# Expert weights loaded in whole-row pieces: two 8 KB runs in each partition in place of 2 KB and 4 KB rows

## The chip, the cores and the metric

The kernel runs on one core of one Trainium2 chip. The metric is the device time of one execution in microseconds (us): 1532.76 us, the median of three runs (1532.17 to 1534.82).

## What is computed

One hybrid decoder layer on 256 tokens of 1024 channels, in float32. Three token mixers (dilated attention, a recurrent mixer, cross-attention) run in parallel and are merged by gates. Then comes a feed-forward with 32 experts, of which each token uses 4. The expert part is what the change touches:

```python
def expert_block(args):
    tok, e = args
    u = x_pad[tok] @ w1[e] + b1[e]                 # w1[e]: 1024 x 2048, float32
    glu = jnp.minimum(u[:, :D_FF], SWIGLU_LIMIT)
    lin = jnp.clip(u[:, D_FF:], -SWIGLU_LIMIT, SWIGLU_LIMIT)
    act = glu * jax.nn.sigmoid(SWIGLU_ALPHA * glu) * (lin + 1.0)
    return act @ w2[e] + b2[e]                     # w2[e]: 1024 x 1024, float32
```

Its input is `rms_norm(x, norm_ffn)`: each row of x divided by its root mean square, times the gain `norm_ffn`.

## The kernel before

The mixers take the first third of the time. The expert part then serves all 32 experts one after the other. For each expert up to 64 tokens (`CAP`) are gathered by a product with a 0/1 matrix, passed through w1, the clamped SwiGLU and w2, and scattered back to x.

**Weights.** An expert has 8 MB of w1 and 4 MB of w2. They come in six pieces of 2 MB (`PIECES`): w1 as four column blocks of 512 columns (piece s holds, for each of the eight blocks of 128 rows, a strip of 512 floats, that is 2 KB), w2 as two pieces of four row blocks each (a whole row is 4 KB). A partition of a w1 piece thus receives eight runs of 2 KB, a partition of a w2 piece four runs of 4 KB. SyncE issues all these transfers in order (`load_piece`, line 1736 in the profile). Eight slots of SBUF hold them (`SLOTS`); the six pieces of expert 0 and the first two of expert 1 are loaded ahead of the expert part, in the order 0, 1, 2, 4, 5, 7, 3, 6. After that a piece is issued when the piece eight places ahead of it has been used by TensorE (`piece_used`, `reached(sp, "slot_used...")`), so piece number m goes to slot m mod 8.

**TensorE, one expert** (`expert` in the tensor block). The two halves of w1's output go to two PSUM banks: U0 (glu) and U1 (lin). The array is used as two column halves, LO and HI, which take 64 tokens each, with two products running side by side. First U0: eight row blocks, LO from piece 0 and HI from piece 1; then U1 from pieces 2 and 3 (line 834). So pieces 0 and 1 come free together after half of the w1 products, and 2 and 3 together at the end. Then: `scatter` of the previous expert (line 813), `turn_u(0)`, which transposes glu (line 820), `gather` for the next expert (line 801), a transpose of the gates (line 846), `turn_u(1)`, another `scatter`, and the w2 products (line 857), which wait for `act_ready`.

**ScalarE** copies U0 and U1 from PSUM to SBUF (`usb`, line 1359 through the helper `copy`), U0 when piece 1 has been used, U1 when piece 3 has been used. **VectorE** adds the biases, clamps and multiplies (lines 1298 to 1312), multiplies the gathered tokens by the gain `norm_ffn` (line 1269), and adds the scattered results to x (line 1276).

Experts 0 to 3 are written out; the other 28 run in a loop of groups of four. Below, pieces and experts are numbered from 0.

**Ahead of the expert part.** SyncE loads the small tables b1, b2, the router's weights and its bias (semaphore `late_landed`), waits for the last gate products, and issues the first eight pieces. VectorE computes `xn = x * rstd` (line 1244) in two instructions, copies b1 (line 1246), and ranks the tokens of each expert (`choose`, line 1204 on).

Of the kernel before, what the change touches and what calls it, by code (L numbers as in the profile page):

```python
# [40 lines left out]
P = 128  # L41
# [107 lines left out]
GROUP = 4  # L149
TURNS = GROUP * PIECES // SLOTS  # L150
QUADS = E // GROUP


def build(nc, A, out):
    ctx = ExitStack()
    with ctx:
# [5 lines left out]
        def S(name):  # L162

            if name not in sems:
                sems[name] = ctx.enter_context(nc.semaphore(name))
            return sems[name]
# [47 lines left out]
        def vcol(name, i=0, n=1):  # L214
            a = ROWS[name][0]
            return vecT[:, a + i:a + i + n]
# [5 lines left out]
        def each(ap, n):  # L222

            return ap.unsqueeze(2).to_broadcast([ap.shape[0], ap.shape[1], n])
# [93 lines left out]
        def piece(eng, g, j, s):  # L318

            i = piece_slot(j, s)  # L320
            eng.wait_ge(S(f"slot_landed{i}"), 16 * piece_no(g, j, s) + 16)
            return slots[i]

        def piece_used(ins, j, s):
            ins.then_inc(S(f"slot_used{piece_slot(j, s)}"), 1)

        def products(eng, g, j, s):

            reached(eng, f"slot_used{piece_slot(j, s)}", piece_no(g, j, s) + 1)
# [62 lines left out]
        lin, actT = EA[:, 5, 0:W], EA[:, 5, W:2 * W]  # L392
        ysb = EA[:, 6, 0:W]
        usb = A1[:, 0, :]
        hnT = A1[:, 0:2, :].rearrange("p a (b t) -> p (a b) t", t=T)
        XG, U0, U1, TU, YB, C0, C1, GB = banks
        LO, HI = slice(0, CAP), slice(CAP, 2 * CAP)
# [5 lines left out]
        def _(pe):  # L403
# [357 lines left out]
            def logits(t):  # L761
                for half in range(2):
                    drained(pe, "nT", t, half)
                pe.wait_ge(S("late_landed"), 16 * 5)
                bank = claim("rl", t)
                for kc in range(KC):
                    ins = mm(bank[:, 0:E], hnT[:, kc, t * P:(t + 1) * P], rw[:, kc, :], start=(kc == 0), stop=(kc == KC - 1))
                done(ins, "rl")
# [9 lines left out]


            bank = claim("b1")  # L780
            for q in range(4):
                ins = nc.tensor.transpose(bank[:, q * P:(q + 1) * P], b1raw[:, q * P:(q + 1) * P], ident)
            done(ins, "b1")
            turn_x(NT - 1)
            logits(NT - 1)
# [37 lines left out]
            def expert(g, j, n):  # L823

                k = GROUP * g + j


                pe.wait_ge(S("xg_evac"), n + 1)
                reached(pe, "act_ready", k)
                for i, bank in enumerate((U0, U1)):  # L830
                    w = [piece(pe, g, j, 2 * i + h) for h in range(2)]
                    for kc in range(KC):
                        for h, s in enumerate((LO, HI)):
                            ins = mm(bank[s, :], xgT[:, kc, :], w[h][:, kc * W:(kc + 1) * W],  # L834
                                     start=(kc == 0), stop=(kc == KC - 1))
                            if kc == KC - 1:
                                piece_used(ins, j, 2 * i + h)
                scatter(n, 0)
                pe.wait_ge(S("u_evac"), 2 * k + 1)
                turn_u(0)  # L840

                pe.wait_ge(S("Gw_ready"), k + 1)
                pe.wait_ge(S("gt_evac"), n + 1)
                gather(n + 1)
                for t in range(NT):
                    ins = nc.tensor.transpose(GB[:, t * P:(t + 1) * P], Gw[:, t, :], ident)
                ins.then_inc(S("gt_filled"), 1)
                pe.wait_ge(S("u_evac"), 2 * k + 2)
                turn_u(1)
                scatter(n, 1)  # L850
                pe.wait_ge(S("act_ready"), k + 1)
                for s in range(2):
                    w = piece(pe, g, j, 4 + s)
                    for c in range(4):

                        for half, hs in enumerate((LO, HI)):
                            ins = mm(YB[hs, :], actT[:, (2 * c + s) * CAP:(2 * c + s + 1) * CAP],  # L857
                                     w[:, c * D + half * W:c * D + (half + 1) * W],
                                     start=(s + c == 0), stop=(s + c == 4))
                    piece_used(ins, j, 4 + s)  # L860
# [27 lines left out]
        def _(dve):  # L888
# [9 lines left out]
            def drain(ins, kind):  # L898
                ins.then_inc(Drained(kind), 1)
# [296 lines left out]

            def choose(t):

                dve.wait_ge(S("late_landed"), 16 * 5)
                dve.wait_ge(S("zero_ready"), 1)  # L1200
                dve.wait_ge(S("rstd_ready"), NORMS.index(("ffn", t)) + 1)
                ps = filled(dve, "rl", t)
                top = small[:, t, :]
                drain(stt(lgt[:, t, :], ps[:, 0:E], rst[:, 4 + t:5 + t], rbias, ALU.mult, ALU.add), "rl")
                drained(dve, "rl", t)
                link(v.max(top, lgt[:, t, :]))

                link(ts(sel[:, t, :], lgt[:, t, :], top[:, 3:4], None, ALU.is_gt))
                ts(eqs[:, t, :], lgt[:, t, :], top[:, 3:4], None, ALU.is_equal)
                link(v.tensor_reduce(flag[:, t:t + 1], sel[:, t, :], AX, ALU.add))  # L1210
                ts(flag[:, 2 + t:3 + t], flag[:, t:t + 1], -1.0, float(TOPK), ALU.mult, ALU.add)
                link(v.tensor_tensor_scan(cnt[:, t, :], eqs[:, t, :], zer, 0.0, ALU.add, ALU.add))
                link(ts(tie[:, t, :], cnt[:, t, :], flag[:, 2 + t:3 + t], None, ALU.is_le))
                link(tt(tie[:, t, :], tie[:, t, :], eqs[:, t, :], ALU.mult))
                tt(sel[:, t, :], sel[:, t, :], tie[:, t, :], ALU.add).then_inc(S("sel_ready"), 1)
                ts(top[:, 7:8], top[:, 0:1], -1.0, None, ALU.mult).then_inc(S("top_ready"), 1)
# [24 lines left out]
            for t in range(NT):  # L1241
                dve.wait_ge(S("rstd_ready"), NORMS.index(("ffn", t)) + 1)
                drained(dve, "wo", t, 1)
                ts(xn[:, t, :], x[:, t, :], rst[:, 4 + t:5 + t], None, ALU.mult).then_inc(S("xn_ready"), 1)
            ps = filled(dve, "b1")
            drain(v.tensor_copy(b1T, ps[:, :]), "b1")
            choose(NT - 1)
            for t in range(NT):
                ps = filled(dve, "rk", t)
# [16 lines left out]

            def gathered(n):
                dve.wait_ge(S("xg_filled"), n + 1)
                tt(xgT, XG[:, :].rearrange("p (k c) -> p k c", c=CAP), each(vcol("norm_ffn", 0, KC), CAP),
                   ALU.mult).then_inc(S("xg_evac"), 1)  # L1270

            def add_back(q, t):
                for half in range(2):
# [78 lines left out]
        def _(act):  # L1352
# [216 lines left out]
            def expert(g, j, n):  # L1569
                k = GROUP * g + j  # L1570
                for i, bank in enumerate((U0, U1)):

                    products(act, g, j, 2 * i + 1)
                    reached(act, "tu_filled", 2 * k)
                    copy(usb[:, i * W:(i + 1) * W], bank[:, :]).then_inc(S("u_evac"), 1)
                act.wait_ge(S("glu_ready"), k + 1)
                a.activation(sig, glu, ACT.Sigmoid, scale=ALPHA).then_inc(S("sig_ready"), 1)
                act.wait_ge(S("gt_filled"), k + 1)
                act.wait_ge(S("c_filled"), 4 * n + 4)
                copy(GTw, GB[:, 0:T]).then_inc(S("gt_evac"), 1)  # L1580
                products(act, g, j, 5)
                copy(ysb, YB[:, :]).then_inc(S("y_evac"), 1)
# [127 lines left out]
        def _(sp):  # L1710
# [17 lines left out]

            def load_piece(e, g, j, s):
                i = piece_slot(j, s)  # L1730
                w1 = A["exp_w1"][0, bass.ds(e, 1), :, :].rearrange("o (k p) n -> p (o k) n", p=P)
                w2 = A["exp_w2"][0, bass.ds(e, 1), :, :].rearrange("o (k p) n -> p (o k) n", p=P)

                reached(sp, f"slot_used{i}", piece_no(g, j, s))
                src, n = (w1[:, :, s * W:(s + 1) * W], W) if s < 4 else (w2[:, 4 * (s - 4):4 * (s - 3), :], D)
                sp.dma_start(slots[i].rearrange("p (k n) -> p k n", n=n), src).then_inc(S(f"slot_landed{i}"), 16)  # L1736

            def load_wo(half):
                if half == 0:
# [33 lines left out]
            sp.wait_ge(S("zero_ready"), 1)  # L1773
            for half, s in enumerate((0, CAP)):
                sp.dma_start(ysb[s:s + E, :], A["exp_b2"][0, :, half * W:(half + 1) * W]).then_inc(S("late_landed"), 16)
            sp.dma_start(b1raw.rearrange("p (q f) -> p q f", f=P),
                         A["exp_b1"][0].rearrange("e (c f) -> (e c) f", f=P).rearrange("(q p) f -> p q f", p=P)).then_inc(S("late_landed"), 16)
            sp.dma_start(rw, A["router_w"][0].rearrange("(k p) e -> p k e", p=P)).then_inc(S("late_landed"), 16)
            sp.dma_start(rbias, A["router_b"].to_broadcast([P, E])).then_inc(S("late_landed"), 16)

# [81 lines left out]
```

## Time and profile before

| what | value |
|---|---|
| median of three runs | 1532.76 us (1532.17 to 1534.82) |
| profiled execution: span from first to last instruction | 1529.5 us |
| profiled execution: its own time | listed only as the span; the median of the runs lies 3.3 us above it |
| TensorE busy, share of the span | 1382.3 us, 90% |
| VectorE busy | 505.3 us, 33% |
| ScalarE busy | 286.7 us, 19% |
| DMA moved | 464.75 MB in 208885 packets, mean 304 GB/s |
| one expert piece (2048 KB), issue to landing, median | 19.7 us |

The profile lists where engines are busy, the chain of work that ended last, and which wait is ended by what. SPq is the queue of SyncE, which only issues transfers; when its instruction lasts long, the queue of the DMA engines is full. A busy share of TensorE is no measure of its load by itself, since its instructions are pipelined.

### The profile page before, as it was taken

How to read it: one execution, taken by the hardware profiler on the slowest of the kernel's cores; microseconds unless marked ns; L12 is line 12 of the kernel's file. 1: busy time of each engine (PE TensorE's matmuls, PEld its weight loads, DVE VectorE, ACT ScalarE, POOL GpSimd, SP SyncE). 2: the span in 40 equal slices, each digit the busy share in tenths (PEclk: the TensorE clock that was granted, in tenths of full speed). 3: DMA queues.
4: the chain of work that ended last, by engine and by line, in shares of the span. 5: the costliest groups of instructions: out<-in, count | busy, mean ns of one | idle time of the engine just before them, and what ended most of it. 6: DMA issues, size and time to landing. Idle time of an engine off the chain costs nothing.

```text
span 1529.5 us, 21369 instructions
## 1 busy us (share of the span) xinstructions
PE 1382.3 (90%) x8777; PEld 788.7 (52%) x8777; DVE 505.3 (33%) x928; ACT 286.7 (19%) x585; POOL 70.2 (5%) x115
## 2 busy tenths in 40 slices
PE   5998998988999899999898888989899899998996
PEld 5857987877994533433343333433334333343332
DVE  5565454556632321231123111222112221122212
ACT  4544244434421100101010000100001001010000
POOL 0111131311000000000000000000000000000000
PEclk9999999999999799999999999999999999999999
DMA  8341352413369699999999999999999999999993
GB/s 271 111 138 58 110 172 78 139 57 111 111 219 374 229 396 393 393 392 394 397 394 393 393 394 397 394 393 393 394 397 394 393 393 394 396 394 393 393 394 126
DMA packets 208885, 464.75 MB, mean 304 GB/s; under 512 B 5662, under 2 KB 26360, under 8 KB 208696
## 3 DMA queue, kind: packets, MB, share of 16 engines
q1 hardware_dynamic: 207300, 461.95, 81.6%
q10 hardware_dynamic: 1524, 1.93, 0.4%
q8 instruction: 44, 0.72, 0.2%
q14 instruction: 17, 0.14, 0.0%
HBM read 462.82 MB, written 1.05 MB: 303 GB/s over the span
## 4 chain that ended last, share of the span: by engine, by line
SPq 52%; PE 36%; DVE 5%; issue 2%; DMA 2%; ACT 1%; POOL 1%; ACTq 0%; DVEq 0%; POOLq 0%
SPq L1736 52%; PE bank L834 5%; PE bank L548 4%; PE bank L857 3%; PE bank L736 3%; PE bank L446 2%; PE bank L447 2%; PE bank L448 2%; PE bank L461 2%; PE bank L463 2%; PE bank L801 2%; PE bank L462 2%; PE bank L748 2%; DMA ring<-in_exp_w 1%; PE bank L500 1%
## 5 line engine op out<-in xcount | busy, mean ns | idle before, releaser
L834 PE MATMUL bank<-ring,EA 128*64 128x512 f32 x1536 | 347.5, 607 | 22.9 <-DMA ring<-in_exp_w 22.6
L1276 DVE TENSOR_TENSOR x<-x,bank 128x512 f32<-128x512 f32 x132 | 84.5, 682 | 681.7 <-PE bank L813 681.7
L834 PEld LDWEIGHTS bank<-ring,EA 128*64 128x64 f32 x1536 | 119.0, 140 | 246.6 <-issue 245.7
L857 PE MATMUL bank<-ring,EA 128*64 128x512 f32 x768 | 180.2, 624 | 44.5 <-DVE EA L1312 44.5
L857 PEld LDWEIGHTS bank<-ring,EA 128*64 128x64 f32 x768 | 55.8, 143 | 167.6 <-issue 122.6
L1359 ACT ACTIVATE A<-bank 128x512 f32<-128x512 f32 x90 | 52.4, 598 | 470.7 <-PE bank L834 447.9
L908 DVE TENSOR_TENSOR w_lo<-ring,w_hi 128x1024 fp32r<-128x1024 f32 x78 | 96.9, 1251 | 94.5 <-ACT w_hi L1359 94.4
L801 PE MATMUL bank<-EA,xn 128*128 128x64 f32 x1056 | 124.9, 278 | 1.1 <-DVE EA L1236 1.1
L801 PEld LDWEIGHTS bank<-EA,xn 128*128 128x128 f32 x1056 | 123.8, 196 | 1.2 <-issue 1.2
L834 PE MATMUL bank<-A,EA 128*64 128x512 f32 x256 | 114.3, 600 | 6.8 <-DMA PY<-in_exp_w 6.8
L834 PE MATMUL bank<-PY,EA 128*64 128x512 f32 x256 | 114.5, 601 | 0.0
L1359 ACT ACTIVATE EA<-bank 128x512 f32<-128x512 f32 (+1 forms) x75 | 36.6, 492 | 388.1 <-PE bank L857 286.0
L1359 ACT ACTIVATE w_hi<-ring 128x1024 fp32r<-128x1024 f32 x78 | 81.7, 1056 | 109.4 <-PE bank L463 67.6
L446 PE MATMUL bank<-h_hi,w_hi 128*128 128x256 f32 x304 | 91.3, 300 | 4.4 <-DVE w_lo L908 4.4
L448 PE MATMUL bank<-h_hi,w_lo 128*128 128x256 f32 x304 | 87.0, 286 | 0.0
L447 PE MATMUL bank<-h_lo,w_hi 128*128 128x256 f32 x304 | 86.9, 286 | 0.0
L834 PEld LDWEIGHTS bank<-A,EA 128*64 128x64 f32 x256 | 35.0, 138 | 80.4 <-issue 80.4
L813 PE MATMUL bank<-EA 64*128 64x512 f32 x264 | 74.5, 641 | 2.1 <-DVE x L1276 1.4
L1298 DVE TENSOR_TENSOR EA<-bank,EA 128x512 f32<-128x512 f32 x64 | 44.0, 688 | 80.8 <-PE bank L820 80.8
L461 PE MATMUL bank<-w_hi,h_hi 128*128 128x512 f32 x160 | 63.7, 398 | 0.0
L463 PE MATMUL bank<-w_hi,h_lo 128*128 128x512 f32 x160 | 62.4, 390 | 0.0
L462 PE MATMUL bank<-w_lo,h_hi 128*128 128x512 f32 x160 | 62.3, 390 | 0.0
(253 smaller groups left out, 1447.2 us busy)
## 6 DMA issues: line engine op xcount, KB each, us to landing
ring<-in_exp_w SPq DMA_DIRECT2D x144, 2048.0 KB, 19.7
PY<-in_exp_w SPq DMA_DIRECT2D x24, 2048.0 KB, 19.5
A<-in_exp_w SPq DMA_DIRECT2D x24, 2048.0 KB, 21.0
ring<-in_w_in SPq DMA_DIRECT2D x39, 1024.0 KB, 5.4
ring<-in_w_branch SPq DMA_DIRECT2D x6, 1024.0 KB, 5.4
ring<-in_w_mem_kv SPq DMA_DIRECT2D x4, 1024.0 KB, 5.2
A<-in_w_out SPq DMA_DIRECT2D x1, 2048.0 KB, 8.1
ring<-in_w_out SPq DMA_DIRECT2D x1, 2048.0 KB, 8.2
```

The lines of the kernel that those rows point to most:

```text
L446: mm(bank[:, 0:T], hi[:, kc, :], h_hi[:, kc, :], start=(kc == 0), stop=False)
L447: mm(bank[:, 0:T], hi[:, kc, :], h_lo[:, kc, :], start=False, stop=False)
L448: ins = mm(bank[:, 0:T], lo[:, kc, :], h_hi[:, kc, :], start=False, stop=(kc == KC - 1))
L461: mm(bank[:, :], h_hi[:, kc, ts_], hi[:, k, :], start=(kc == 0), stop=False)
L462: mm(bank[:, :], h_hi[:, kc, ts_], lo[:, k, :], start=False, stop=False)
L463: ins = mm(bank[:, :], h_lo[:, kc, ts_], hi[:, k, :], start=False, stop=(kc == KC - 1))
L801: ins = mm(XG[:, kc * CAP:(kc + 1) * CAP], xn[:, t, kc * P:(kc + 1) * P], G[:, t, :], start=(t == 0), stop=(t == NT - 1))
L834: ins = mm(bank[s, :], xgT[:, kc, :], w[h][:, kc * W:(kc + 1) * W], start=(kc == 0), stop=(kc == KC - 1))
L857: ins = mm(YB[hs, :], actT[:, (2 * c + s) * CAP:(2 * c + s + 1) * CAP], w[:, c * D + half * W:c * D + (half + 1) * W], start=(s + c == 0), ...
L908: tt(part_quarter(w_lo, q), raw_quarter(dve, q), part_quarter(w_hi, q).bitcast(F32), ALU.subtract).then_inc(S("w_lo_ready"), 1)
L1359: return a.activation(o, i, ACT.Copy)
L1736: sp.dma_start(slots[i].rearrange("p (k n) -> p k n", n=n), src).then_inc(S(f"slot_landed{i}"), 16)
```

## The change

w1 is no longer cut into column blocks but into row blocks: a piece holds 2 x 128 whole rows, 8 KB each, so a partition receives two runs of 8 KB. For w2 a partition receives neighbouring rows 2p and 2p + 1 of a block of 256, again two runs of 8 KB. Size, number and order of the pieces stay.

Since a w1 piece now holds two row blocks of all columns, TensorE goes through the pieces in the outer loop and through U0 and U1 in the inner one. Each piece comes free after a quarter of the w1 products; U0 is complete one pair of products ahead of U1, and a new semaphore `u0_filled` tells ScalarE so. Rows of w2 are now interleaved by two, so the channels of u are permuted to match: ScalarE's copies read PSUM with a step of two, and b1 is loaded, transposed and copied in the same order. The gain `norm_ffn` moves from the gathered tokens of each expert to `xn` once: it is loaded to all partitions (a sixth late transfer of 512 KB ahead of the router's weights), the two instructions that make `xn` become multiplications with a tensor operand, and `gathered` becomes a plain copy.

```diff
@@ build
+RUN1 = 1
+RUN2 = 2
+        ffn_gain = EA[:, 7, :]
@@ tensor: logits
-                pe.wait_ge(S("late_landed"), 16 * 5)
+                pe.wait_ge(S("late_landed"), 16 * 6)
@@ tensor: b1
-            for q in range(4):
-                ins = nc.tensor.transpose(bank[:, q * P:(q + 1) * P], b1raw[:, q * P:(q + 1) * P], ident)
+            turned_b1 = b1raw.rearrange("r (q p j) -> r q j p", j=RUN2, p=P)
+            for q in range(4 // RUN2):
+                for i in range(RUN2):
+                    c = q * RUN2 + i
+                    ins = nc.tensor.transpose(bank[:, c * P:(c + 1) * P], turned_b1[:, q, i, :], ident)
@@ tensor: expert
-                for i, bank in enumerate((U0, U1)):
-                    w = [piece(pe, g, j, 2 * i + h) for h in range(2)]
-                    for kc in range(KC):
-                        for h, s in enumerate((LO, HI)):
-                            ins = mm(bank[s, :], xgT[:, kc, :], w[h][:, kc * W:(kc + 1) * W],
-                                     start=(kc == 0), stop=(kc == KC - 1))
-                            if kc == KC - 1:
-                                piece_used(ins, j, 2 * i + h)
+                for s in range(4):
+                    w = piece(pe, g, j, s)
+                    for row in range(2):
+                        kc = 2 * s + row
+                        for i, bank in enumerate((U0, U1)):
+                            for h, hs in enumerate((LO, HI)):
+                                c = 2 * i + h
+                                ins = mm(bank[hs, :], xgT[:, kc, :], w[:, row * 2 * D + c * W:row * 2 * D + (c + 1) * W],
+                                         start=(kc == 0), stop=(kc == KC - 1))
+                            if kc == KC - 1 and i == 0:
+                                ins.then_inc(S("u0_filled"), 1)
+                    piece_used(ins, j, s)
@@ vector: choose
-                dve.wait_ge(S("late_landed"), 16 * 5)
+                dve.wait_ge(S("late_landed"), 16 * 6)
@@ vector: xn and b1
-                ts(xn[:, t, :], x[:, t, :], rst[:, 4 + t:5 + t], None, ALU.mult).then_inc(S("xn_ready"), 1)
+                dve.wait_ge(S("late_landed"), 16 * 6)
+                for j in range(RUN1):
+                    def by_run(row):
+                        return row.rearrange("q (k p j) -> q k j p", j=RUN1, p=P)[:, :, j, :]
+                    ins = stt(xn[:, t, :].rearrange("q (k j p) -> q k j p", j=RUN1, p=P)[:, :, j, :], by_run(x[:, t, :]),
+                              rst[:, 4 + t:5 + t], by_run(ffn_gain), ALU.mult, ALU.mult)
+                ins.then_inc(S("xn_ready"), 1)
-            drain(v.tensor_copy(b1T, ps[:, :]), "b1")
+            drain(v.tensor_copy(b1T.rearrange("p (q r j) -> p q j r", j=RUN2, r=P),
+                                ps[:, :].rearrange("p (q j r) -> p q j r", j=RUN2, r=P)), "b1")
@@ vector: gathered
-                tt(xgT, XG[:, :].rearrange("p (k c) -> p k c", c=CAP), each(vcol("norm_ffn", 0, KC), CAP),
-                   ALU.mult).then_inc(S("xg_evac"), 1)
+                v.tensor_copy(xgT, XG[:, :].rearrange("p (k c) -> p k c", c=CAP)).then_inc(S("xg_evac"), 1)
@@ scalar: expert
-                    products(act, g, j, 2 * i + 1)
+                    if i == 0:
+                        act.wait_ge(S("u0_filled"), k + 1)
+                    else:
+                        products(act, g, j, 3)
-                    copy(usb[:, i * W:(i + 1) * W], bank[:, :]).then_inc(S("u_evac"), 1)
+                    copy(usb[:, i * W:(i + 1) * W].rearrange("q (k j p) -> q k j p", j=RUN2, p=P),
+                         bank[:, :].rearrange("q (k p j) -> q k j p", j=RUN2, p=P)).then_inc(S("u_evac"), 1)
@@ sync: load_piece and late loads
-                w1 = A["exp_w1"][0, bass.ds(e, 1), :, :].rearrange("o (k p) n -> p (o k) n", p=P)
-                w2 = A["exp_w2"][0, bass.ds(e, 1), :, :].rearrange("o (k p) n -> p (o k) n", p=P)
+                w1 = A["exp_w1"][0, bass.ds(e, 1), :, :].rearrange("o (k p j) n -> p (o k) (j n)", p=P, j=RUN1)
+                w2 = A["exp_w2"][0, bass.ds(e, 1), :, :].rearrange("o (k p j) n -> p (o k) (j n)", p=P, j=RUN2)
-                src, n = (w1[:, :, s * W:(s + 1) * W], W) if s < 4 else (w2[:, 4 * (s - 4):4 * (s - 3), :], D)
-                sp.dma_start(slots[i].rearrange("p (k n) -> p k n", n=n), src).then_inc(S(f"slot_landed{i}"), 16)
+                runs = 2 // RUN1 if s < 4 else 4 // RUN2
+                src = w1[:, runs * s:runs * (s + 1), :] if s < 4 else w2[:, runs * (s - 4):runs * (s - 3), :]
+                sp.dma_start(slots[i].rearrange("p (k n) -> p k n", k=runs), src).then_inc(S(f"slot_landed{i}"), 16)
-            sp.dma_start(b1raw.rearrange("p (q f) -> p q f", f=P),
-                         A["exp_b1"][0].rearrange("e (c f) -> (e c) f", f=P).rearrange("(q p) f -> p q f", p=P)).then_inc(S("late_landed"), 16)
+            sp.dma_start(b1raw.rearrange("p (q f) -> p q f", f=P * RUN2),
+                         A["exp_b1"][0].rearrange("e (c f) -> (e c) f", f=P * RUN2).rearrange("(q p) f -> p q f", p=P)).then_inc(S("late_landed"), 16)
+            sp.dma_start(ffn_gain, A["norm_ffn"].to_broadcast([P, D])).then_inc(S("late_landed"), 16)
```

## Rows read from the trace of the kernel before

**Rows 1.** The page, GB/s in 40 equal slices of the span.

```profile
GB/s 271 111 138 58 110 172 78 139 57 111 111 219 374 229 396 393 393 392 394 397 394 393 393 394 397 394 393 393 394 397 394 393 393 394 396 394 393 393 394 126
```

**Rows 2.** Chain that ended last, in order of time: start us, us, what; eight experts apart.

```profile
786.99 8.83 SPq L1736
...
1042.38 8.83 SPq L1736
```

**Rows 3.** Windows of the expert part: us, each engine's busy us, PEclk, DMA share, GB/s.

```profile
541.48:757.00 215.52, 201.21 (x1056) 86.74 (x1052) 52.16 (x105) 20.82 (x37) 0.00 (x0) 1.00 1.04 393
757.00:1486.00 729.00, 660.43 (x3336) 288.44 (x3338) 171.41 (x345) 63.90 (x114) 0.00 (x0) 0.97 1.04 394
```

**Rows 4.** Timeline of TensorE: start us, us, engine line op tiles xcount [idle before <-releaser].

```profile
643.35 1.13 PE L813 MATMUL bank<-EA 64*128 64x512 f32 x4
...
672.92 1.13 PE L813 MATMUL bank<-EA 64*128 64x512 f32 x4
...
681.73 7.09 PE L857 MATMUL bank<-ring,EA 128*64 128x512 f32 x32 [1.86 <-DVE EA L1312]
...
806.62 8.78 PE L857 MATMUL bank<-ring,EA 128*64 128x512 f32 x32 [1.86 <-DVE EA L1312]
...
1493.10 7.09 PE L834 MATMUL bank<-ring,EA 128*64 128x512 f32 x32 [2.03 <-DMA ring<-in_exp_w]
1500.12 1.13 PE L813 MATMUL bank<-EA 64*128 64x512 f32 x4
```

**Rows 5.** DMA of 466 to 474 us, w1 pieces alone: packets, MB, share of 16 engines.

```profile
DMA packets 1542, 3.09 MB, mean 387 GB/s; under 512 B 31, under 2 KB 31, under 8 KB 1542
```

**Rows 6.** DMA of 480 to 487 us, w2 pieces alone.

```profile
DMA packets 719, 2.87 MB, mean 410 GB/s; under 512 B 17, under 2 KB 17, under 8 KB 719
```

**Rows 7.** DMA of 10 to 11.5 us: q10 loads rows of 8256 B.

```profile
DMA packets 340, 0.63 MB, mean 419 GB/s; under 512 B 1, under 2 KB 301, under 8 KB 301
...
q10 hardware_dynamic: 39, 0.32, 54.7%
```

**Rows 8.** DMA of 10 to 11 us, the same load.

```profile
q10 hardware_dynamic: 18, 0.15, 39.2%
```

**Rows 9.** Timeline of SyncE's queue, the first expert's reloads.

```profile
519.20 22.86 SPq L1736 DMA_DIRECT2D ring<-in_exp_w  x6
```

**Rows 10.** Windows of 2 us, columns as in Rows 3.

```profile
507.00:509.00 2.00, 2.00 (x12) 2.00 (x11) 0.00 (x0) 0.00 (x0) 0.00 (x0) 0.50 0.00 0
...
521.00:523.00 2.00, 2.00 (x12) 0.69 (x10) 0.00 (x0) 0.00 (x0) 0.00 (x0) 1.00 0.95 351
```

**Rows 11.** Timeline of TensorE, ScalarE and SyncE's queue, experts 0 and 1.

```profile
510.99 15.05 PE L834 MATMUL bank<-ring,EA 128*64 128x512 f32 x64 [0.36 <-DVE EA L1269]
...
534.57 7.09 PE L857 MATMUL bank<-ring,EA 128*64 128x512 f32 x32 [1.64 <-DVE EA L1312]
...
538.26 3.80 SPq L1736 DMA_DIRECT2D ring<-in_exp_w  x2
...
555.32 1.13 PE L813 MATMUL bank<-EA 64*128 64x512 f32 x4
555.46 0.60 ACT L1359 ACTIVATE A<-bank 128x512 f32<-128x512 f32 x1 [6.27 <-PE bank L834]
556.38 0.66 PE L820 MATMUL bank<-const,A 128*128 128x128 f32 x4
```

**Rows 12.** Timeline of VectorE ahead of the experts.

```profile
450.64 1.22 DVE L908 TENSOR_TENSOR w_lo<-ring,w_hi 128x1024 fp32r<-128x1024 f32 x1
...
495.15 1.41 DVE L1244 TENSOR_SCALAR xn<-x,rst 128x1024 f32<-128x1024 f32 x2
496.47 0.68 DVE L1246 COPY EA<-bank 128x512 f32<-128x512 f32 x1
498.30 0.25 DVE L1204 SCALAR_TENSOR_TENSOR EA<-bank,rst,EA 128x32 f32<-128x32 f32 x1 [1.15 <-PE bank L767]
...
510.24 0.69 DVE L1269 TENSOR_TENSOR EA<-bank,vecT 128x512 f32<-128x512 f32 x1 [4.18 <-PE bank L801]
```

## The prediction

> **What bounds the kernel now.** I read the slices first: from the slice at about 535 us to the end the DMA moves 393 to 397 GB/s without a break, while before that it stands mostly under half of it [rows 1]. The chain of waits runs back through SyncE's queue, whose only work is issuing expert pieces, and repeats itself exactly after eight experts: 1042.38 - 786.99 = 255.39, so 31.92 us for one expert [rows 2]. For 12 MB (12.58 million bytes) that is 394 GB/s: the transfers are the bound. How far behind is TensorE? It is busy 90% in the windows, but the number to take is its own period where it did not yet wait for data: from 643.35 to 672.92, 29.57 us [rows 4]. Eight pieces lie in SBUF when the expert part starts, and this store is eaten up by 2.3 to 2.6 us per expert, so the first seven experts run at TensorE's pace and the rest at the DMA's. The last expert still waits for a w1 piece before its second half (at 1493.10) [rows 4]. So a faster transfer is worth at most about 2.35 us per expert, and then TensorE is late next.
>
> **The rate of 8 KB runs.** A stretch with w1 pieces alone moves 387 GB/s [rows 5], one with w2 pieces alone 410 GB/s [rows 6]. A piece has 2,097,152 bytes: 5.42 us in 2 KB packets, 5.115 us in 4 KB packets. Check: 4 x 5.42 + 2 x 5.115 = 31.91 against 31.92. Each of 16 engines has 64 packets of a w1 piece and 32 of a w2 piece: 84.7 ns for 2 KB and 159.8 ns for 4 KB. So 2 KB more cost 75.1 ns, and each packet some 9.6 ns on top. By this line an 8 KB packet takes 159.8 + 150.2 = 310 ns, a piece (16 packets per engine) 4.96 us, an expert 29.76 us (423 GB/s). Do rows of 8 KB stay whole? The load of the constants has rows of 8256 B, and 39 packets of q10 carry 0.32 MB: they do. Their time is the other end: 54.7% of 16 x 1.5 us over 39 is 337 ns [rows 7], and 39.2% of 16 x 1 us over 18 is 348 ns [rows 8], but beside 300 small packets of another queue on the same engines, which lengthens each. Scaled to 8192 B: 334 and 346 ns. I take 310 ns, since 2 KB and 4 KB packets of the same queue and the same stream lie on the line; the ends are 310 and 346 ns, with 320 ns (two 4 KB packets, nothing gained over w2's rate) the nearest row between.
>
> The Trainium skill, "DMA: Bandwidth & Descriptors" (Specifications), puts line rate at transfers of 512 B and more. By that 2 KB runs would lose nothing and the rate would stay; 387 against 410 GB/s in this trace speaks against it, and what it would make of the time is the third rival below.
>
> **TensorE's part of the expert.** The products of w1 are the same 32, with the same 64 records, in another order; 16 pairs take 13.7 us, so a piece now takes four pairs, 3.43 us. I cost the order at nothing: the w2 products already take both halves from one piece, 7.09 us for eight pairs, the same as eight pairs of w1 (L857 and L834) [rows 4]. New is that U0 is complete only one pair (0.86 us) before U1. U1's copy starts at 555.46 and lasts 0.60 [rows 11], so U0's would start at about 554.6 and end at 555.2; `turn_u(0)` starts at 556.38, behind the scatter. 1.2 us of cover, twice what a copy takes: even a copy of double length by the step of two in PSUM ends at 555.8 in time, and U1's copy then ends at 557.0, before `turn_u(1)`, which stands behind the gather. Beyond that the cost would be 1 us of TensorE for each us. Behind these copies on ScalarE waits only the sigmoid, which waits for VectorE anyway. `gathered` as a copy takes 0.68 (the copy of b1, same shape and also from PSUM [rows 12]) where it took 0.69: nothing.
>
> **Ahead of the experts.** Two products with a tensor operand of 128x1024 at 1.22 us each (the nearest row, L908) in place of 1.41 us for both: +1.0 us. Behind them VectorE copies b1 and then sits idle 1.15 us for the router's product [rows 12], so this is just covered; without the cover it would be 1 us once. Their new wait for the late loads costs nothing: the first `choose`, earlier on VectorE, has waited for the same semaphore. The sixth late transfer is 512 KB in rows of 4 KB, 1.3 us at 410 GB/s, on SyncE's queue ahead of the router's table; SyncE then waits for the last gate products before the first expert piece, and TensorE needs the router's table only tens of us later. At most 1.3 us of DMA, and the first eight pieces are in before 507 us, where the DMA moves nothing [rows 10], 4 us ahead of the expert part at 510.99. Nothing.
>
> **What the earlier release gives.** The reloads begin with slot 0. It came free at 519.20 [rows 9] and data flowed 2.0 us later: the window from 521 shows 351 GB/s, a stretch full but for its first 0.2 us [rows 10]. Now slot 0 is free three pieces before the end of the first products: 510.99 + 15.05 - 3 x 3.43 = 515.8. Pieces 8 to 11 then follow each other from 517.8 to 537.6. But piece 12 goes to slot 4, which is used only at 538.26 [rows 11], so the DMA stands still for some 2.6 us: most of the start won is lost, and piece 12 is in at 538.26 + 2.0 + 4.96 = 545.2. From there no slot holds the stream up (piece 18 may start at 569.5 and its turn is at 570).
>
> **The sum.** DMA side: the critical piece is the fourth of the last expert, number 189, that is 29.5 experts behind piece 12. First the same reckoning on the kernel before: 521.2 + 4 x 5.42 + 5.115 = 548.0, + 29.5 x 31.92 = 1489.6; TensorE got it at 1493.10, 3.5 us later (landing, small gaps), and I carry these 3.5. After: 548.7 + 29.5 x 29.76 = 1426.6. TensorE side: the scatter behind expert 4's w1 stands at 643.35; 27 periods of 29.57 lead to 1441.7 for the last expert (before: 1500.12), and its fourth piece is needed 3.43 us earlier, at 1438.3. The DMA is 11.7 us ahead, so TensorE is the bound to the end; the DMA would take over from 30.16 us per expert, 314 ns a packet, 417 GB/s. Gain 1500.12 - 1441.7 = 58.4 us; what follows (1529.5 - 1500.12) stays. Span 1471.1.
>
> One thing is added. TensorE waits 1.86 us before the w2 products in each loop expert. Sometimes the granted clock then falls to half (1.2 GHz) and the w2 products take 8.78 in place of 7.09 us; there are six rows like that at 806.62 from 757 us on, in 24 experts, and none in the seven before, where the clock reads 1.00 [rows 3, 4]. So far the wait for the DMA swallowed these 1.69 us; with TensorE as the bound they count. Between none and 6/24 of 27 experts (0 to 11.4 us) I take half, 3.4 falls, 5.7 us. Span 1476.8. The runs' median lies 3.3 us above the span of before (1532.76 against 1529.5), which I leave: **1480 us**, 3.4% less.
>
> **Rivals.**
> 1. *8 KB packets run at w2's rate, 410 GB/s.* For: the measured step ends at 4 KB. Against: the line through the two points has no knee. 30.69 us per expert: piece 189 at 548.7 + 905.4 = 1454.1, 15.8 us late; the clock's falls hide behind it. 1471.1 + 15.8 + 3.3 = 1490.
> 2. *8 KB packets are slow.* One engine writes one partition for longer, and less of one packet overlaps the next: the share of 16 engines is above 1 throughout, which says that packets overlap [rows 3]. At 346 ns, as in rows 8: 33.2 us per expert, piece 189 at 1528, 89.5 us late: 1564, slower than before. At rows 7's 334 ns it is 1531, no change. It turns slower from 336 ns a packet on. Against: those rows are taken beside another queue.
> 3. *The rate does not move* (31.92 us per expert): the DMA stays the bound, and only the earlier restart and the later need of the fourth piece remain. 548.7 + 941.6 = 1490.3, 52 us late: 1526, 0.4% faster.
> 4. *The new order costs TensorE*, U0's copy late or two banks in turn: 0.3 us per expert is 10 us, 1490; only 1.9 us per expert would bring back the old time, and nothing in the rows is that long.
>
> **How the numbers follow.** Forecast 0.60; rival 1 0.22; rival 2 slower than before 0.05, and near 334 ns 0.03; rival 3 0.06; rival 4 0.04. The forecast's own range is 1468 (no fall of the clock, and VectorE's wait slightly shorter) to 1488 (all falls). With rival 1 and a little beyond it the range is 1468 to 1500, which leaves out rivals 2 and 3 and the tails, under 2 in 10. A measurement of this kernel tells about 0.2%, 3 us, from no change. Faster: 0.60 + 0.22 + 0.06 + 0.04 = 0.92; same 0.03; slower 0.05.
>
> **What would show it.** Right: in w1 and w2 stretches alike some 423 GB/s until the store is full, 256 packets a piece; then a DMA that pauses for slots, SyncE waiting for TensorE's releases and not for a full queue; waits of L857 for VectorE as the only ones in TensorE's rows, a period of 29.57 us, the scatter (L813 before) of the last expert near 1442 to 1448; the first reload issued at 515.8. U0's copy some 0.9 us ahead of U1's. Rival 1: 410 GB/s and TensorE waiting for pieces late in the run. Rival 2: under 392 GB/s. Rival 4: a wait at `turn_u(0)` or more than 13.73 us for the w1 products. Wrong altogether if TensorE's period is not the one read at 643 to 673 us when the DMA is faster beside it.

## The result: 1481 us, 3.4% faster, and the profile after

The changed kernel takes 1480.97 us, median of four runs (1479.58 to 1483.57), against 1532.47 us (1531.54 to 1534.82) for the kernel before; ratio 0.9665, 95% interval 0.9651 to 0.9678. The forecast was 1480. The total came out closer than its parts: three terms missed by 1.5 to 3 us each, and one of them had the opposite sign to the others. They are taken up below. The profiled execution was the slowest of the four: span 1481.8 us, its own time 1483.57.

The page of the kernel after, bandwidth in 40 slices and the DMA's packets (that of before: [rows 1]):

```profile
GB/s 280 115 108 93 115 148 81 143 58 131 95 166 321 257 385 420 422 421 421 420 422 422 422 422 422 422 418 422 422 422 422 422 422 421 422 422 420 421 343 30
DMA packets 94085, 465.27 MB, mean 314 GB/s; under 512 B 5678, under 2 KB 26120, under 8 KB 44744
```

The expert part runs at 422 GB/s in place of 394, with 94085 packets in place of 208885, and 49341 of them (94085 less 44744) are of 8 KB or more: the rows stay whole. In the slice before the last the DMA is done early (343), and then idle.

TensorE's waits in the expert part of the kernel after (engine line waited for: us in total, times, longest us):

```profile
PE bank L867 <- DVE EA L1329: 55.6, 30, 1.9
```

That is the only line: no wait for a piece is left. And SyncE, whose queue was the chain of before [rows 2], now waits for TensorE to release slots (the same columns; 93.6 us for both lines together in the kernel before):

```profile
SPq L1758 <- PE bank L867: 449.7, 60, 13.6
SPq L1758 <- PE bank L843: 383.1, 124, 24.7
```

This second view proves nothing by itself: the last kernel of the experiments has nearly the same two lines (386.4 and 421.6 us) while TensorE waits for its pieces. It is the missing waits for pieces that show which side is the bound.

TensorE's timeline of the kernel after, the last experts (start us, us, engine line op tiles; L819 is L813 of before, L843 is L834, L867 is L857). They answer to [rows 4]:

```profile
1392.99 1.13 PE L819 MATMUL bank<-EA 64*128 64x512 f32 x4
...
1401.80 7.09 PE L867 MATMUL bank<-ring,EA 128*64 128x512 f32 x32 [1.86 <-DVE EA L1329]
...
1422.55 1.13 PE L819 MATMUL bank<-EA 64*128 64x512 f32 x4
...
1438.35 13.91 PE L843 MATMUL bank<-ring,EA 128*64 128x512 f32 x64
1452.19 1.13 PE L819 MATMUL bank<-EA 64*128 64x512 f32 x4
```

The period is 1422.55 - 1392.99 = 29.56 us, the one read from before at 643 to 673 us. The w1 products of the last expert run through in 13.91 us, where before they broke off for a piece. The scatter behind them starts at 1452.19 in place of 1500.12.

Start of the expert part and the first reload in the kernel after, TensorE, SyncE's queue and ScalarE (they answer to [rows 9, 11]):

```profile
512.37 15.29 PE L843 MATMUL bank<-ring,EA 128*64 128x512 f32 x64 [0.36 <-DVE EA L1287]
517.40 26.28 SPq L1758 DMA_DIRECT2D ring<-in_exp_w  x6
526.85 0.60 ACT L1376 ACTIVATE A<-bank 128x512 f32<-128x512 f32 x1 [14.42 <-PE bank L843]
527.71 0.60 ACT L1376 ACTIVATE A<-bank 128x512 f32<-128x512 f32 x1 [0.26 <-PE bank L843]
528.65 0.66 PE L826 MATMUL bank<-const,A 128*128 128x128 f32 x4
536.18 7.09 PE L867 MATMUL bank<-ring,EA 128*64 128x512 f32 x32 [1.64 <-DVE EA L1329]
```

The first reload is issued 5.0 us after the first product (before: 8.2), and U0's copy stands 0.86 us ahead of U1's and ends 1.2 us before the transpose that needs it.

### The profile page after: what moved, and what is told of

Its sections match the earlier page's. It is cut to its first block, busy times and chain, and to the rows that moved or that the text cites. A ratio compares the mean times of both kernels' runs of the same rounds, so it can differ in the third digit from the quotient of the medians.

```text
span 1481.8 us, 21307 instructions
## 1 busy us (share of the span) xinstructions
PE 1364.2 (92%) x8777; PEld 778.5 (53%) x8777; DVE 507.1 (34%) x928; ACT 286.6 (19%) x585; POOL 70.3 (5%) x115
## 2 busy tenths in 40 slices
DMA packets 94085, 465.27 MB, mean 314 GB/s; under 512 B 5678, under 2 KB 26120, under 8 KB 44744
## 4 chain that ended last, share of the span: by engine, by line
PE 85%; DVE 9%; issue 2%; ACT 1%; DMA 1%; POOL 1%; DVEq 0%; ACTq 0%; POOLq 0%
PE bank L843 30%; PE bank L867 16%; PE bank L807 8%; PE bank L551 4%; PE bank L739 3%; PE bank L449 3%; PE bank L450 2%; PE bank L451 2%; PE bank L819 2%; PE bank L826 2%; PE bank L464 2%; PE bank L466 2%; PE bank L465 2%; PE bank L751 2%; DVE EA L1325 2%
## 5 line engine op out<-in xcount | busy, mean ns | idle before, releaser
L843 PE MATMUL bank<-ring,EA 128*64 128x512 f32 x1536 | 336.5, 594 | 0.4 <-DVE EA L1287 0.4
L843 PEld LDWEIGHTS bank<-ring,EA 128*64 128x64 f32 x1536 | 111.6, 138 | 219.4 <-issue 218.7
L867 PE MATMUL bank<-ring,EA 128*64 128x512 f32 x768 | 175.2, 610 | 44.5 <-DVE EA L1329 44.5
L867 PEld LDWEIGHTS bank<-ring,EA 128*64 128x64 f32 x768 | 54.8, 140 | 163.6 <-issue 118.6
L819 PE MATMUL bank<-EA 64*128 64x512 f32 x264 | 74.5, 641 | 2.1 <-DVE x L1293 1.4
L449 PEld LDWEIGHTS bank<-h_hi,w_hi 128*128 128x128 f32 x304 | 59.0, 194 | 5.5 <-issue 4.8
L450 PEld LDWEIGHTS bank<-h_lo,w_hi 128*128 128x128 f32 x304 | 59.1, 194 | 0.5
L451 PEld LDWEIGHTS bank<-h_hi,w_lo 128*128 128x128 f32 x304 | 58.9, 194 | 0.0
```

The lines of the kernel that those rows point to most:

```text
L449: mm(bank[:, 0:T], hi[:, kc, :], h_hi[:, kc, :], start=(kc == 0), stop=False)
L450: mm(bank[:, 0:T], hi[:, kc, :], h_lo[:, kc, :], start=False, stop=False)
L451: ins = mm(bank[:, 0:T], lo[:, kc, :], h_hi[:, kc, :], start=False, stop=(kc == KC - 1))
L819: mm((C0, C1)[half][:, :], GTw[s, t * P:(t + 1) * P], ysb[s, :], start=True, stop=True).then_inc(S("c_filled"), 1)
L843: ins = mm(bank[hs, :], xgT[:, kc, :], w[:, row * 2 * D + c * W:row * 2 * D + (c + 1) * W], start=(kc == 0), stop=(kc == KC - 1))
```

## Experiments

The experiments set two theories against each other. **A** is the prediction's: the kernel before is bound by the DMA, the packet size sets its rate, and after the change TensorE's own period is the bound, with the falls of its clock on top. **B**, which was not among the prediction's rivals in this form: the gain comes from the order of the products and the earlier, single release of slots. Rates below are those of the expert part.

### Packet size alone, with the new order kept

The slots, the products and the releases are those of the changed kernel; a piece is only issued as several transfers, so that packets get shorter. The first is the control for the number of transfers (two; the kernel with 2 KB packets has four, and no control of its own).

```diff
-            eng.wait_ge(S(f"slot_landed{i}"), 16 * piece_no(g, j, s) + 16)
+            eng.wait_ge(S(f"slot_landed{i}"), 32 * piece_no(g, j, s) + 32)      # four transfers: 64
-                sp.dma_start(slots[i].rearrange("p (k n) -> p k n", k=runs), src).then_inc(S(f"slot_landed{i}"), 16)
+                for c in range(2):                                             # control: one run of 8 KB each
+                    sp.dma_start(slots[i].rearrange("p (k n) -> p k n", k=runs)[:, c:c + 1, :],
+                                 src[:, c:c + 1, :]).then_inc(S(f"slot_landed{i}"), 16)
+                for c in range(2):                                             # 4 KB packets (2 KB: four of 512)
+                    part = slice(c * 1024, (c + 1) * 1024)
+                    sp.dma_start(slots[i].rearrange("p (k n) -> p k n", k=runs)[:, :, part],
+                                 src[:, :, part]).then_inc(S(f"slot_landed{i}"), 16)
```

> The changed kernel, each piece issued as two transfers of 1 MB, one for each run of 8 KB; packets stay 8 KB. Control for the next two. If only the packet size counts: 1481 us, within 4, DMA at 422 GB/s in the expert part. If the number of transfers costs the DMA more than 0.3 us a piece, the DMA takes over and the time rises above 1490.

> The changed kernel, each piece as two transfers of 1 MB, one for each half of the columns, so packets are 4 KB; order of the products and release of the slots as in the changed kernel. Packet-size theory: 410 GB/s, 30.7 us per expert; the last expert's fourth piece lands near 1455.7 us, its scatter at 1459, time 1490 (TensorE waits for pieces in the last experts, falls of the clock hidden behind it). Rival, the gain came from the order of the products and the earlier release of slots: 1481, no change.

> The same with four transfers of 512 KB by quarters of the columns: packets of 2 KB for w1 and w2 alike, new order of products kept. Packet-size theory: 387 GB/s, 32.5 us per expert, the fourth piece of the last expert near 1509.6, time 1544 (slower than the kernel before, whose w2 came in 4 KB packets). Rival (order and release): 1481, or at most 1500.

Measured, with the ratio to the kernel before: control 1482.98 us, 0.9671 (0.9655 to 0.9688); 4 KB packets 1493.04 us, 0.974 (0.9724 to 0.9756); 2 KB packets 1545.28 us, 1.0079 (1.006 to 1.0098). That is 2.0, 3.0 and 1.3 us above what A said, and B's 1481 is excluded for the two with shorter packets. With 2 KB packets throughout, the new order is 0.8% slower than the kernel before, which had 4 KB for w2. Windows of 757 to 1400 us of the control, the 4 KB and the 2 KB kernel, one fence each (window us, then busy us and count of PE, PEld, DVE, ACT, POOL, then PEclk, DMA share, GB/s):

```profile
757.00:1400.00 643.00, 603.45 (x3154) 262.62 (x3150) 159.90 (x321) 60.88 (x109) 0.00 (x0) 0.99 1.01 421
```

```profile
757.00:1400.00 643.00, 593.58 (x3094) 254.65 (x3090) 156.51 (x315) 60.11 (x107) 0.00 (x0) 0.99 1.03 410
```

```profile
757.00:1400.00 643.00, 566.43 (x2892) 238.88 (x2890) 149.05 (x300) 55.52 (x99) 0.00 (x0) 0.98 1.05 387
```

421, 410 and 387 GB/s: the rates of [rows 5, 6] come back in another order of the rows, so it is the packet and not the place of the data that sets them. The 387 is the same in [rows 5], where a whole piece was one transfer, and here, where it is four.

Part of the gain is B's all the same. The new order with exactly the packets of before was not run; an estimate comes from the 2 KB kernel: with w2 in 4 KB packets it would need 2 x (5.42 - 5.115) = 0.61 us less per expert, 18 us in 29.5 experts, and come to 1527. That is 5 to 6 us under the kernel before; the rest of the 51 us, some 46, goes with the packets.

The last scatter behind w1 of the 4 KB and the 2 KB kernel:

```profile
1460.67 1.13 PE L819 MATMUL bank<-EA 64*128 64x512 f32 x4
```

```profile
1514.59 1.13 PE L819 MATMUL bank<-EA 64*128 64x512 f32 x4
```

A's reckoning had them at 1459 and 1513 (1509.6 and 3.43 for the last two row blocks).

### Is TensorE the bound, and how far ahead is the DMA?

Half of the gather left out (the tokens of the second half are not gathered), transfers untouched:

```diff
-                    for t in range(NT):
+                    for t in range(1):
                         ins = mm(XG[:, kc * CAP:(kc + 1) * CAP], xn[:, t, kc * P:(kc + 1) * P], G[:, t, :],
-                                 start=(t == 0), stop=(t == NT - 1))
+                                 start=True, stop=True)
```

> The changed kernel, gathering only tokens of the first half (16 of the 32 gather products of each expert left out), all transfers as they are: TensorE's period falls by 1.76 us to 27.8 us per expert. Theory (TensorE is the bound in the changed kernel, the DMA some 10 us behind it plus what the clock's falls add): the DMA takes over at 29.8 us per expert, fourth piece of the last expert near 1430, time 1465. Rival, TensorE not the bound: 1481. If the DMA had much more in hand: 27 x 1.76 less, about 1433.

Measured 1456.85 us (1454.74 to 1457.89). TensorE was the bound; the DMA takes over before the whole 27 x 1.76 us are gained. The time is 8 us under my number: TensorE's w2 products of expert 0, whose release restarts the stream, begin at 528.87 and not at 536.18, and the whole DMA side moves by those 7.3 us. Some 5.2 of them come from the first gather and the one of expert 0, which are halved too; the other 2.1 were there already at the last gate products (457.97 against 460.04), ahead of the edit. Its two largest waits, in the expert part (engine line waited for: us in total, times, longest us):

```profile
PE bank L867 <- DVE EA L1329: 59.0, 32, 1.9
PE bank L843 <- DMA ring<-in_exp_w: 16.1, 20, 1.3
```

The other way to shorten TensorE's period keeps the whole computation. Both halves of u are complete at almost the same time now, so the second transpose need not wait behind the gather:

```diff
                 turn_u(0)
+                pe.wait_ge(S("u_evac"), 2 * k + 2)
+                turn_u(1)
 ...
                 ins.then_inc(S("gt_filled"), 1)
-                pe.wait_ge(S("u_evac"), 2 * k + 2)
-                turn_u(1)
                 scatter(n, 1)
```

> The changed kernel with the second transpose of u (turn_u(1)) right behind the first, ahead of the gather: both halves of u are complete and copied by then, so VectorE's four operations on lin run beside the gather and the wait of 1.86 us before the w2 products goes. TensorE's period falls to 27.7 us and the DMA takes over at 29.8 us per expert, as in the run with half the gather: there the last scatter behind w1 came 896.5 us after the first w2 products began. Here these begin at 534.5, so the scatter is expected at 1431, time 1461. Rival (the wait is hidden by something else, or the DMA has no lead): 1481.

Measured 1459.58 us, 0.9531 (0.9515 to 0.9547). TensorE's timeline of this kernel:

```profile
530.94 7.09 PE L867 MATMUL bank<-ring,EA 128*64 128x512 f32 x32
...
912.16 3.65 PE L843 MATMUL bank<-A,EA 128*64 128x512 f32 x16 [0.44 <-DMA A<-in_exp_w]
917.12 3.65 PE L843 MATMUL bank<-PY,EA 128*64 128x512 f32 x16 [1.31 <-DMA PY<-in_exp_w]
...
927.60 7.09 PE L867 MATMUL bank<-ring,EA 128*64 128x512 f32 x32
...
1397.88 1.13 PE L819 MATMUL bank<-EA 64*128 64x512 f32 x4
...
1427.70 1.13 PE L819 MATMUL bank<-EA 64*128 64x512 f32 x4
```

The wait before L867 is gone, and waits for pieces are back. From the first w2 products to the last scatter it is 1427.70 - 530.94 = 896.8 us; with half the gather it was 1425.41 - 528.87 = 896.5. Two different ways to shorten TensorE's period end at the same DMA floor, 29.82 us per expert (1427.70 - 1397.88).

The same edit on the kernel before:

> The kernel before with only the early second transpose of u (as in the run with that edit on the changed kernel). TensorE's period falls by 1.86 us, but the DMA is the bound at 31.9 us per expert: 1532, no change beyond 4 us. If TensorE's part were the bound also before: some 50 us less.

Measured 1531.59 us, 0.9986 (0.9975 to 0.9997), while TensorE's waits for pieces grew to 76.7 us (26.9 in the same stretch of the kernel before). What is worth 21 us behind the faster transfers is worth about 2 (0.5 to 4) ahead of them. Its waits from 541 to 1440 us:

```profile
PE bank L834 <- DMA ring<-in_exp_w: 58.2, 19, 3.8
PE bank L834 <- DMA PY<-in_exp_w: 18.5, 6, 3.8
```

### What the falls of the clock cost

Ten transposes that nobody reads fill most of TensorE's wait before the w2 products:

```diff
+                for i in range(10):
+                    nc.tensor.transpose(U1[:, 0:P], ident, ident)
                 pe.wait_ge(S("act_ready"), k + 1)
```

> The changed kernel with ten transposes of the identity into the unused U1 bank while TensorE waits for act_ready (work whose result nobody reads). Theory: the five falls of the granted clock after 541 us come with this idle stretch and cost 1.69 us each, since TensorE is the bound; with none left the time is 8.5 us lower, 1475 for a profiled run, about 1474. Rival: the falls have another cause or cost nothing: 1481.

Measured 1472.96 us, 0.9611 (0.9595 to 0.9628), 8.0 us less than the changed kernel's 1480.97; the profiled executions are 1475.5 and 1481.8. One of the changed kernel's falls, and the same place in the kernel with the transposes (timelines of TensorE):

```profile
951.35 8.78 PE L867 MATMUL bank<-ring,EA 128*64 128x512 f32 x32 [1.93 <-DVE EA L1329]
```

```profile
558.90 1.13 PE L819 MATMUL bank<-EA 64*128 64x512 f32 x4
...
949.59 1.31 PE L862 MATMUL bank<-const 128*128 128x128 f32 x10
951.60 7.09 PE L869 MATMUL bank<-ring,EA 128*64 128x512 f32 x32 [0.69 <-DVE EA L1331]
...
1445.61 1.13 PE L819 MATMUL bank<-EA 64*128 64x512 f32 x4
```

The profile of the changed kernel has five falls in the expert part (w2 products that start at 713.0, 951.4, 982.6, 1309.7 and 1341.0 us); this one has none between 541 and 1446 us. It is not the luck of one execution: the profiles of the three other kernels that wait as the changed one does and never for a piece (the control, 16 KB runs alone, w2 in 4 KB) have five falls each, and the two with the early transpose, where this wait is gone, have none. From expert 1's scatter to expert 31's it is 1445.61 - 558.90 = 886.7 us, against 1452.19 - 556.93 = 895.3 in the changed kernel: 8.6 us for five falls, 1.7 each.

### The parts of the change, and longer runs

w2 in 4 KB runs in the changed kernel, and w2 in 8 KB runs in the kernel before (there with the permuted b1 and the strided copies that it needs):

```diff
-RUN2 = 2
+RUN2 = 1
```

> The changed kernel with w2 back in runs of 4 KB (RUN2 = 1), w1 in runs of 8 KB. The DMA then needs 4 x 4.97 + 2 x 5.115 = 30.1 us per expert; the last expert's fourth piece comes near 1439, before TensorE needs it at 1440 plus what the clock's falls add. Theory: no change against the changed kernel, 1481 within 4. If every piece's rate counts: 0.3 us per expert, 9 us more.

> The kernel before with only its w2 pieces in runs of 8 KB; w1 in column blocks, order of the products, and the gain in gathered as they were. The DMA is the bound there, so each us of a piece counts: 4 x 5.42 + 2 x 4.97 = 31.6 in place of 31.9 us per expert, 29.5 x 0.3 = 9 us less than before, 1523 to 1524. If w2's packets don't count: 1532.

Measured 1482.04 us, 0.9667 (0.9644 to 0.969), with the changed kernel, and 1524.39 us, 0.9943 (0.9926 to 0.9961), with the kernel before. The same 0.3 us per expert is worth about 9 us where the DMA is the bound and nothing measurable where TensorE is. The gain `norm_ffn` that moved to `xn` was not run by itself; its rows are taken up below.

16 KB runs, alone and with the early transpose:

```diff
-RUN1 = 1
-RUN2 = 2
+RUN1 = 2
+RUN2 = 4
```

> The changed kernel with runs of 16 KB (RUN1 = 2, RUN2 = 4). The line through 2 and 4 KB gives 610 ns for a 16 KB packet, 430 GB/s. TensorE is the bound already at 8 KB, so no change is expected: 1481, within 4. Rival (the DMA still bounds part of the run): up to 10 us less. If packets of 16 KB are cut or slow, the rate in the trace stays at 422 GB/s or less.

> The early transpose and the 16 KB runs together. If e5 is bound by the DMA and the rate follows the line: 29.3 us per expert in place of 29.8, last scatter behind w1 near 1416, time 1446. If 16 KB packets are no faster than 8 KB ones: 1461, as e5. If TensorE bounds e5: no gain over it either.

Measured 1483.37 us, 0.968 (0.9659 to 0.9702), alone: no gain over 8 KB. Together with the early transpose 1446.64 us, 0.9438 (0.9422 to 0.9454): the best of all, 34 us under the changed kernel. The windows of this last kernel (columns as above), and its last scatters:

```profile
757.00:1400.00 643.00, 619.42 (x3228) 261.94 (x3226) 165.53 (x336) 61.72 (x110) 0.00 (x0) 1.00 1.01 428
```

```profile
1389.21 1.13 PE L819 MATMUL bank<-EA 64*128 64x512 f32 x4
...
1418.59 1.13 PE L819 MATMUL bank<-EA 64*128 64x512 f32 x4
```

29.38 us per expert and 428 GB/s; the line had said 29.30 and 430. Its waits, of SyncE's queue and of TensorE:

```profile
SPq L1758 <- PE bank L843: 421.6, 124, 26.6
SPq L1758 <- PE bank L867: 386.4, 60, 10.1
```

```profile
PE bank L843 <- DMA ring<-in_exp_w: 17.8, 15, 1.3
```

TensorE still waits for pieces, so the DMA is the bound here, although SyncE waits for slots as long as in the changed kernel.

## Why the prediction was right, and where its terms missed

**The bound and what follows it.** Right, and shown from both sides: a shorter period of TensorE takes 2 us off before the change (1531.59 against 1533.61 in the same series) and 21 us after it (1459.58). The piece-by-piece wait that ended before's last w1 products (1493.10) [rows 4] is gone. One sign did not come: once the store was full, the DMA was to pause for slots. It pauses once, for the 2.6 us worked out behind piece 11 (the windows of 2 us from 537 to 543 move 397, 37 and 262 GB/s, which is 2.7 us of standstill), and then runs practically without a gap (420 to 422 GB/s in nearly every slice of the page) until all pieces are in:

```profile
539.00:541.00 2.00, 2.00 (x12) 0.62 (x10) 0.00 (x0) 0.00 (x0) 0.00 (x0) 1.00 0.15 37
```

```profile
1436.00:1438.00 2.00, 2.00 (x12) 0.67 (x10) 0.00 (x0) 0.00 (x0) 0.00 (x0) 1.00 0.92 381
1438.00:1440.00 2.00, 2.00 (x12) 0.67 (x10) 0.00 (x0) 0.60 (x1) 0.00 (x0) 1.00 0.03 12
```

The reason lies in two periods that are almost the same: TensorE's is 29.56 us, or 29.84 with its falls (895.3 us for 30 experts), and the DMA's 29.82. The DMA never fills the store. It is busy all the time and still not the bound, because it started ahead and does not lose that lead within 32 experts.

**The rate.** The line through 2 and 4 KB packets gave 310 ns for 8 KB; 422 GB/s are 16 x 8192 / 422 = 310.6 ns. The slow rows [rows 7, 8], 337 and 348 ns, don't hold for this stream; that the other queue beside them lengthened them, as the prediction has it, no run shows. Rival 1, w2's rate for all, was run: 1493 against its 1490. Rivals 2 and 3, a rate under 392 GB/s and one that doesn't move, are excluded by the 422 itself. The rule of the Trainium skill, "DMA: Bandwidth & Descriptors" (Specifications), by which transfers of 512 B and more run at line rate, doesn't hold in these runs: 387, 410, 422 and 428 GB/s at 2, 4, 8 and 16 KB.

**TensorE's part.** The order costs nothing: 13.91 us for the 64 records in one row, the 13.7 of the working and the last record's end. U0's copy took the same 0.60 us with its step of two and was in time, as worked out. That excludes rival 4. `gathered` took 0.68 us (median), as worked out.

**Ahead of the experts.** The two products for `xn` took 2.47 us (2.44 expected), and the idle time behind them covered it: from the last logits' start to the ranks it is 501.92 - 496.89 = 5.03 us against 500.53 - 495.33 = 5.20. The expert part began at 512.37 in place of 510.99. I had carried 510.99. TensorE's last gate products (L739, 1.89 us) already start 1.6 us late, at 460.04 against 458.47, and SyncE's weight loads at 424.33 against 422.76, ahead of any line that the change touches. It is a difference between executions: the kernel before with only the early transpose, unchanged up to the experts, has its last gate products at 460.23, and the changed kernel cut in two transfers has them at 458.31.

**The DMA's restart.** 515.8 was forecast for the first reload, and 517.40 minus the 1.4 us by which the part began late is 516.0.

**The terms that were mis-sized.** Forecast for the profiled execution: span 1476.8, found 1481.8. The missing 5 us: 1.4 to 1.6 from the late start; five falls of the clock where I had taken half of a bound, 3.4 (8.5 in place of 5.7 us: 2.8); some 0.6 of rests. And 3.3 us were added for what lies around the span, as the distance of the median of the runs. That was wrong by its logic: the profiled executions here show 1.8 to 1.9 us between their span and their own time (1483.57 - 1481.8), so the span of before belongs to a run of about 1531.3, under the median. On the other side the profiled execution after was the slowest of its four; the others have spans of 1477.7 to 1479.4, so they had fewer falls or an earlier start; no trace shows which. 1476.8 + 1.8 would have said 1478.6. That the forecast of 1480 landed within 1 us of the median was luck: these misses, up to 3 us, cancelled; a range narrower than about 5 us could not have been defended.

**The DMA's lead.** It was put at 11.7 us without the falls. By the runs: TensorE uses the last expert's fourth piece at 1452.19 - 3.43 = 1448.8, while at the DMA's pace it would have been used at about 536.18 + 896.6 - 3.43 = 1429.4. 19.4 us, that is 11.7 and the five falls' 8.5 less 0.8. The DMA's last rows agree: it is done at about 1438, and the fourth piece came two pieces, 9.9 us, earlier, at 1428. This lead is what the early transpose then took.

## What to carry to other kernels

When a stream of weights is the bound, fit the time of a packet from two row lengths that the trace already has, extend the line, and then work out the pace of the engine that comes next: the smaller of the two gains is what the change brings. Every small thing that the stream used to hide (a wait of 1.9 us, a fall of the clock) becomes worth its price on the day the stream stops being the bound, so re-try edits that had measured next to nothing before. Which side is the bound shows in what the engine waits for; a loading queue that waits for slots was seen with either bound. Take the time around a span from a run that has both, not from a median.

## What the runs showed of the hardware

The cost of a DMA packet is a straight line from 2 to 16 KB on this chip: at 387, 410, 422 and 428 GB/s on 16 engines it is 84.7, 159.8, 310.6 and 612.5 ns, some 9.5 ns on top of 37.6 ns per KB; the last lies 2 ns above the line through the first two. Splitting a 2 MB piece into two transfers cost nothing measurable (1482.98 against 1480.97 us, with ranges that overlap, and 421 against 422 GB/s). And ten otherwise useless transposes in a wait of 1.9 us kept the granted clock at 1.00 (2.4 GHz) from 541 to 1446 us, where it had fallen to half five times: idle time of TensorE had a price of 8 us beyond itself.
